# A three-pass decoder layer: one load for four input tiles, recurrent state stepped over 128 tokens instead of 64, and order offsets per program part

### What is the reference?

```python
xn = rmsnorm(x, norm_mix_w)
z = xn @ w_in                                   # -> q, f, i, og, u, v, gate_a, gate_b
fg = lb + (1.0 - lb) * sigmoid(f_pre)           # forget gate
q, k, log_f, v = silu(q_pre), 1.0 - fg, log(fg), i_in
# per head, S is 128 x 128; the reference works in chunks of c = 64 tokens:
def step(S, blk):
    qb, kb, vb, gb = blk
    b = cumsum(gb)                              # log decay within the chunk
    o_inter = (qb * exp(b)) @ S
    scores = causal sum over k of qb * kb * exp(b_t - b_s)
    o = o_inter + scores @ vb
    S = exp(b_end) * S + (kb * exp(b_end - b)).T @ vb
    return S, o
o_a = rmsnorm(o_rec * sigmoid(og), hgrn_norm_w)
# branch B (a causal 128x128 mixing of u, v), the gated merge, a convolutional FFN
# and a per-layer embedding follow
```

### Which lines change?

The x of quarters 1 to 3 comes in one transfer of 2 MB, not four of 512 KB. The scan's pattern is made on the chip by two memsets, so the first table of constants is smaller (144 columns instead of 656), and it is issued ahead of x. The first quarter's last square is split between ScalarE and VectorE; its normalised copy is stored only after the weights, whose loads wait for the second x tile instead of the fourth. The state is stepped over 128 tokens: keys and queries of the two halves of 64 are brought to one reference point by three multiplies of 256 elements on GpSimd for each head and quarter, and there are 4 steps a quarter. The factor 1-f is no longer made by an operation of its own: tanh gets the opposite sign, the factor's logarithm goes into the bias of the second exponential, and k comes out of one `scalar_tensor_tensor`. Offsets in a table `ORDER`, by program part and engine, are added to `prio` in passes 1 and 2. A few durations in the scheduler's cost model are changed too.

```diff
+ORDER = {
+    "T01": 200, "T30": -40, "T33": -20, ("T00", "pool"): -300, ("T01", "dve"): -300, ("T10", "dve"): 200,
...
+}
...
-        o.prio = o.idx + shift + self.prio_shift
-        o.pkt = min(16384 if eng == "pool" else 8192, max(512, dma // P))
+        o.prio = o.idx + shift + self.prio_shift + ORDER.get(self.part, 0) + ORDER.get((self.part, eng), 0)
+        o.part = self.part
+        o.pkt = min(16384, max(512, dma // P))
...
-    pQT = L.pool(512, BF16, 5); pKT = L.pool(512, BF16, 3); pKH = L.pool(512, BF16, 5); pSC = L.pool(512, BF16, 5)
-    pG = L.pool(512, F32, 2); pT = L.pool(512, F32, 3); pSB = L.pool(512, BF16, 8)
+    pQT = L.pool(512, BF16, 3); pQ2 = L.pool(512, BF16, 6, nsub=2); pKT = L.pool(1024, BF16, 3, nsub=2); pKH = L.pool(512, BF16, 6); pSC = L.pool(512, BF16, 6)
+    pG = L.pool(512, F32, 2); pT = L.pool(512, F32, 3); pSB = L.pool(512, BF16, 5)
...
+        if u in (1, 2, 3):
+            four = [pXT.new() for _ in range(4)]
+            whole = g.arena[:, four[0].lo // 4:four[3].hi // 4]
+            x_loads.append(E.load(whole, r2(src), four, P * nt * 32, extra=gate))
...
+            if u == 0 and k2 == 3:
+                E.act(sqv[:, 0], xv_[:, 0], AF.Square, [x], [(sq, 0)], psum=False)
+                E.tt(sqv[:, 1], xv_[:, 1], xv_[:, 1], ALU.mult, [x], [(sq, 1)])
+            else:
+                E.act(sqv, xv_, AF.Square, [x], [sq], psum=False)
...
-        E.store(d_xn[u].ap, xn[:, 0:8 * nt], [xn], P * 2048 * n, [d_xn[u]])
+        xn_stores.append((d_xn[u], xn, nt))
+        if u != 0:
+            store_xn()
...
-    ld(early, c_early, P * 656 * 4, shift=40)
-    ld(identb, c_identb, 32768, shift=40)
+    E.memset(scan_.ap, 1.0, [scan_])
+    E.memset(scan_.ap.rearrange("p (c s) -> p c s", s=32)[:, :, 0:1], 0.0, [scan_])
+    ld(early, c_early, P * 144 * 4, shift=-40)
...
-                  extra=[x_loads[1 if h == 0 else 3]])
+                  extra=[x_loads[1]])
...
-        prev.append(wload(t, t.ap, r2(w_in[bi]), 2 * 1024 * 1024, extra=[x_loads[3]]))
+        prev.append(wload(t, t.ap, r2(w_in[bi]), 2 * 1024 * 1024, extra=[x_loads[1]]))
...
-    X1_GATE = prev[-3]
+    X1_GATE = prev[5]
+    store_xn([W_LAST])
...
-            E.act(tf.ap, p.f(), AF.Tanh, [p], [tf], scale=0.5)
-            k = pK.new()
-            E.ts(k.ap, tf.ap, nhoml(h), homl(h), ALU.mult, ALU.add, [tf, lbt], [k], rate=2.0)
-            E.act(tf.ap, tf.ap, AF.Ln, [tf, lbt], [tf], scale=homl(h), bias=omh(h), psum=False)
+            E.act(tf.ap, p.f(), AF.Tanh, [p], [tf], scale=-0.5)
+            lf = pK.new()
+            E.act(lf.ap, tf.ap, AF.Ln, [tf, lbt], [lf], scale=nhoml(h), bias=omh(h), psum=False)
...
+            E.act(gh, gh, AF.Exp, [(ge, h)], [(ge, h)], psum=False)
+            gh2 = gh.rearrange("p (i e) -> p i e", e=2)
+            gabh = gab[:, h * 4:h * 4 + 4]
+            E.tt(gabh, gh2[:, :, 0], gh2[:, :, 1], ALU.mult, [(ge, h)], [(gab, h)], eng="pool")
...
-            E.act(R[:, 1:513], R[:, 1:513], AF.Exp, [R], [R], scale=-1.0, psum=False)
+            E.act(R[:, 1:513], R[:, 1:513], AF.Exp, [R, lnh], [R], scale=-1.0, bias=lnh[:, h:h + 1], psum=False)
...
-            E.tt(kt.ap, k.ap, R[:, 1:513], ALU.mult, [k, R], [kt])
+            E.stt(ktw, tr_, 1.0, Rv, ALU.add, ALU.mult, [tf, R], [(kt, 0)]).dur = 960.0
+            E.tt(kt3[:, :, 1, :], kt3[:, :, 0, :], gh2[:, :, 1:2].broadcast_to([P, 4, 64]), ALU.mult,
+                 [(kt, 0), (ge, h)], [(kt, 1)], eng="pool")
+            q2 = pQ2.new()
+            E.tt(v2(q2.ap)[:, :, 0, :], v2(qt.ap)[:, :, 0, :], gh2[:, :, 0:1].broadcast_to([P, 4, 64]), ALU.mult,
+                 [qt, (ge, h)], [(q2, 0)], eng="pool")
+            E.tt(v2(q2.ap)[:, :, 1, :], v2(qt.ap)[:, :, 1, :], gabh.unsqueeze(2).broadcast_to([P, 4, 64]), ALU.mult,
+                 [qt, (gab, h)], [(q2, 1)], eng="pool")
...
+            E.trs([(p.b(i * P, (i + 1) * P), kt[:, i * 256 + 64:i * 256 + 192], identb.ap) for i in range(4)],
...
-        for c in range(8):
...
+        for i in range(4):
+            E.mms([(p.f(h * P, (h + 1) * P), ks[h][:, i * P:(i + 1) * P], vts[i][:, h * P:(h + 1) * P], True, True)
+                   for h in range(4)], ks + [vts[i]], [p])
...
+                E.tt(h4(G.ap), h4(T_prev[0].ap), gabv[:, i, :].unsqueeze(2).broadcast_to([P, 4, P]), ALU.mult,
+                     [T_prev[0], gab], [G], eng="pool")
+                E.tt(T.ap, G.ap, p.f(), ALU.add, [G, p], [T])
+                E.act(sb.ap, T_prev[0].ap, AF.Copy, [T_prev[0]], [sb], psum=False)
```

More of the change, by code:

```diff
@@ L41 @@
         AF.Ln: frozenset(("log",))}
+ORDER = {
[17 rows of a table added]
+}
 class Op:
     __slots__ = ("idx", "eng", "fn", "deps", "dur", "tset", "dma", "is_out", "ps", "nd", "succ",
-                 "ready", "start", "end", "tok", "prio", "pkt", "left")
+                 "ready", "start", "end", "tok", "prio", "pkt", "left", "part")
 class Tile:
@@ L148, in __init__ @@
         self.prio_shift = 0
+        self.part = None
     def place(self, lo, size, cols, dt, nsub):
@@ L529, in tt @@
         n = _free(out)
-        dur = (n + 151) / 0.96 if eng == "dve" else 200 + 2.1 * n
+        dur = (n + 151) / 0.96 if eng == "dve" else (200 + 2.1 * n if n != 256 else 820.0)
         if op == ALU.pow:
@@ L614, in _build @@
     c_identb = din("c_identb", [P, P], BF16)
-    c_early = din("c_early", [P, 16 + 512 + P])
+    c_early = din("c_early", [P, 16 + P])
     c_late = din("c_late", [P, 4 + 8 + 16 + P + 512 + 1024])
@@ L657, in _build @@
     pXT = L.pool(1024, F32, 4)
-    pSQX = L.pool(1024, BF16, 2)
-    early = L.one(16 + 512 + P, F32)
-    onesb = L.one(P, BF16); lbt = L.one(12, F32)
+    pSQX = L.pool(1024, BF16, 2, nsub=2)
+    early = L.one(16 + P, F32); scan_ = L.one(512, F32)
+    onesb = L.one(P, BF16); lbt = L.one(12, F32); lnh = L.one(4, F32)
     lnc = L.one(8, F32); masks = L.one(P, F32)
@@ L693, in _build @@
     nwc = lambda i: cconv[:, 8 * NJ + 8 * (i - 1):8 * NJ + 8 * i]
-    scanp = early[:, 16:528]
-    maskp = early[:, 528:528 + P]
+    scanp = scan_.ap
+    maskp = early[:, 16:16 + P]
     r2 = lambda ap: ap.rearrange("p a b -> p (a b)")
@@ L703, in norm_in @@
         src = xsT if u == "s" else xpT[u]
[L704 to L708, removed]
+        if u in (1, 2, 3):
+            four = [pXT.new() for _ in range(4)]
+            whole = g.arena[:, four[0].lo // 4:four[3].hi // 4]
+            assert four[3].hi - four[0].lo == 16384
+            x_loads.append(E.load(whole, r2(src), four, P * nt * 32, extra=gate))
+            xts = [(x, x.ap.rearrange("p (k t) -> p k t", k=2)) for x in four]
+        else:
+            for k2 in range(4):
+                x = pXT.new()
+                xv_ = x[:, 0:2 * nt].rearrange("p (k t) -> p k t", k=2)
+                x_loads.append(E.load(xv_, src[:, k2 * 2:(k2 + 1) * 2, :], [x], P * nt * 8, extra=gate))
+                xts.append((x, xv_))
         xn = (pXNS if u == "s" else pXN).new()
@@ L720, in norm_in @@
         E.act(rs[:, 0:nt], p.f(0, nt), AF.Ln, [p, epsc], [rs], scale=1.0 / D, bias=epsc[:, 0:1])
-        E.act(rs[:, 0:nt], rs[:, 0:nt], AF.Exp, [rs], [rs], scale=-0.5, psum=False)
+        rs_ops.append(E.act(rs[:, 0:nt], rs[:, 0:nt], AF.Exp, [rs], [rs], scale=-0.5, psum=False))
         for k in range(8):
@@ L725, in norm_in, with store_xn @@
                   [x, early, rs], [(xn, k)])
-        E.store(d_xn[u].ap, xn[:, 0:8 * nt], [xn], P * 2048 * n, [d_xn[u]])
+        xn_stores.append((d_xn[u], xn, nt))
+        if u != 0:
+            store_xn()
         return xn, xv
     x_loads = []
+    rs_ops = []
+    xn_stores = []
+    def store_xn(extra=()):
+        d, xn, nt = xn_stores.pop(0)
+        E.load(d.ap, xn[:, 0:8 * nt], [d], P * 16 * nt, reads=[xn], extra=extra)
     E.memset(epsc[:, 0:1], EPS, [epsc])
@@ L733, in _build @@
     E.memset(onesb.ap, 1.0, [onesb])
-    ld(early, c_early, P * 656 * 4, shift=40)
-    ld(identb, c_identb, 32768, shift=40)
+    E.memset(scan_.ap, 1.0, [scan_])
+    E.memset(scan_.ap.rearrange("p (c s) -> p c s", s=32)[:, :, 0:1], 0.0, [scan_])
+    E.act(epsc[:, 2:3], epsc[:, 0:1], AF.Ln, [epsc], [epsc])
+    ld(early, c_early, P * 144 * 4, shift=-40)
     xns = {0: norm_in(0)}
@@ L750, in _build @@
         v = t.ap.rearrange("p (k n) -> p k n", n=512)
-        prev.append(wload(t, t.ap, r2(w_in[bi]), 2 * 1024 * 1024, extra=[x_loads[3]]))
+        prev.append(wload(t, t.ap, r2(w_in[bi]), 2 * 1024 * 1024, extra=[x_loads[1]]))
         wv[n] = (v, t)
     W_LAST = prev[-1]
-    X1_GATE = prev[-3]
+    X1_GATE = prev[5]
+    store_xn([W_LAST])
+    ld(identb, c_identb, 32768, extra=[prev[0]], shift=-200)
     E.tt(lbt[:, 0:4], early[:, 0:4], early[:, 4:8], ALU.subtract, [early], [lbt])
-    E.act(lbt[:, 0:4], lbt[:, 0:4], AF.Tanh, [lbt], [lbt], scale=0.5)
+    E.act(lbt[:, 0:4], lbt[:, 0:4], AF.Tanh, [lbt], [lbt], scale=0.5).deps.add(rs_ops[0])
     E.ts(lbt[:, 4:8], lbt[:, 0:4], 0.25, -0.25, ALU.mult, ALU.add, [lbt], [lbt])
@@ L759, in _build @@
```

(89 more changed lines are left out.)

10 lines of the change are left out of this document (3 added, 7 removed), and 16 rows, old and new, of the table ORDER.

### What does the profiler show before the change?

The page is one execution under the profiler, slowest core; times in us unless marked ns, Lnnn a source line. Parts: engine busy times, 40 slices in busy tenths (PEclk is TensorE's granted clock), DMA queues, the critical chain, the costliest instruction groups (busy, mean ns, idle before and its releaser), DMA issues.

```text
span 1090.9 us, 19952 instructions; the slowest of 8 cores (1085.2 to 1090.9 us)
## 1 busy us (share of the span) xinstructions
PE 1033.8 (95%) x5666; PEld 492.4 (45%) x5666; DVE 689.7 (63%) x1128; ACT 558.3 (51%) x1070; POOL 432.0 (40%) x579
## 2 busy tenths in 40 slices
PE   4969989899999999999999999999999999999995
PEld 1424454354444445643444444555444444444442
DVE  2667767878445654554888888999897333323333
ACT  3758777484432442232667767888766222222223
POOL 1033344536224833231544444655533333333332
PEclk9999999999999999999999999999999999999998
DMA  9943152469965787946791113950566455363422
GB/s 182 186 122 138 62 170 78 146 131 194 230 214 198 206 269 127 229 165 137 173 190 40 56 52 87 158 115 21 149 196 174 135 175 149 101 193 102 102 68 68
DMA packets 80795, 155.24 MB, mean 142 GB/s; under 512 B 40240, under 2 KB 47152, under 8 KB 77360
## 3 DMA queue, kind: packets, MB, share of 16 engines
q1 hardware_dynamic: 71616, 118.25, 34.0%
q0 software_dynamic: 9072, 35.72, 20.4%
HBM read 129.91 MB, written 51.10 MB: 166 GB/s over the span
## 4 chain that ended last, share of the span: by engine, by line
PE 80%; DVE 6%; DMA 4%; ACT 3%; issue 3%; POOL 3%; DVEq 0%; SPq 0%; POOLq 0%; ACTq 0%
PE bank L583 80%; DMA arena<-xpT 2%; ACT arena L525 2%; DVE arena L548 2%; DVE arena L533 2%; POOL arena L533 2%; ACT L525 1%; POOL arena L554 1%; DMA arena<-st_h 1%; DVE arena L564 1%; PE bank L581 1%; DVE arena L542 0%; DMA arena<-v_lnw 0%; DMA o_hs<-arena 0%; PE bank L591 0%
## 5 line engine op out<-in xcount | busy, mean ns | idle before, releaser
L583 PE MATMUL bank<-arena 128*128 128x512 bf16 (+2 forms) x5334 | 1022.2, 353 | 38.9 <-ACT arena L525 19.0
L583 PEld LDWEIGHTS bank<-arena 128*128 128x128 bf16 (+1 forms) x5334 | 476.8, 98 | 569.3 <-issue 71.2
L533 POOL TENSOR_TENSOR arena<-arena 128x512 bf16<-128x512 f32 (+7 forms) x412 | 361.7, 884 | 372.9 <-DVE arena L548 171.2
L548 DVE SCALAR_TENSOR_TENSOR arena<-bank,arena 128x511 f32<-128x511 f32 (+3 forms) x502 | 317.2, 658 | 62.1 <-PE bank L583 23.0
L525 ACT ACTIVATE arena<-arena 128x512 f32<-128x512 f32 (+8 forms) x318 | 213.2, 689 | 244.2 <-DVE arena L533 96.8
L525 ACT ACTIVATE arena<-bank,arena 128x512 f32<-128x512 f32 (+1 forms) x264 | 183.7, 703 | 102.8 <-PE bank L583 101.0
L525 ACT ACTIVATE arena<-bank 128x2 f32<-128x2 f32 (+5 forms) x404 | 140.6, 357 | 163.4 <-PE bank L583 125.0
L533 DVE TENSOR_TENSOR arena<-arena,bank 128x512 f32<-128x512 f32 (+1 forms) x121 | 78.7, 658 | 128.0 <-PE bank L583 115.5
L548 DVE SCALAR_TENSOR_TENSOR arena<-arena 128x512 f32<-128x512 f32 (+5 forms) x112 | 94.9, 868 | 79.2 <-ACT arena L525 67.6
L548 DVE SCALAR_TENSOR_TENSOR arena<-arena,bank 128x512 f32<-128x512 f32 (+2 forms) x108 | 70.2, 655 | 72.3 <-ACT arena L525 44.7
L540 POOL TENSOR_SCALAR arena<-arena 128x1 f32<-128x1 f32 x68 | 19.7, 289 | 144.8 <-ACT arena L525 139.5
(11 more groups left out here) (22 smaller groups left out, 70.8 us busy)
## 6 DMA issues: line engine op xcount, KB each, us to landing
arena<-w_up POOLq DMA_DIRECT2D x22, 512.0 KB, 9.4
d_g<-arena SPq DMA_DIRECT2D x20, 512.0 KB, 3.1
arena<-d_g SPq DMA_DIRECT2D x20, 512.0 KB, 7.3
arena<-xpT SPq DMA_DIRECT2D x16, 512.0 KB, 7.0
arena<-w_in POOLq DMA_DIRECT2D x8, 1024.0 KB, 17.1
arena<-xp SPq DMA_DIRECT2D x16, 512.0 KB, 8.3
d_h<-arena SPq DMA_DIRECT2D x16, 512.0 KB, 6.4
arena<-d_h SPq DMA_DIRECT2D x16, 512.0 KB, 4.1
```

The source lines that it names most:

```text
L533: return self.g.op(eng, lambda e: e.tensor_tensor(out=_rv(out), in0=_rv(a), in1=_rv(b), op=op), reads, writes, dur)
L548: return self.g.op("dve", lambda e: e.scalar_tensor_tensor(out=_rv(out), in0=_rv(a), scalar=s, in1=_rv(b), op0=op0, op1=op1), reads, write ...
L583: r = e.matmul(_rv(out), l, rh, start=st, stop=sp)
```

### What were the times without the change?

| | before |
|---|---|
| time, median of 3 runs | 1098.25 us (1096.87 to 1106.23) |
| the profiled execution's own time | 1092.47 us |
| span of the profiled core, core 0 | 1090.9 us (cores 1085.2 to 1090.9) |
| TensorE busy | 1033.8 us, 95% |
| VectorE busy | 689.7 us, 63% |
| ScalarE busy | 558.3 us, 51% |
| GpSimd busy | 432.0 us, 40% |
| mean granted clock of TensorE, core 0 | 0.989 |

### What was predicted before the run?

The prediction took TensorE to bound the kernel as a whole, with holes in pass 1 made by other engines and transfers. Its terms, 6 + 2 + 5 + 2 - 1 = 14 us, gave 1084 us, range 1073 to 1096 us.

### Did it help?

Run time went down by 3.0%.

The changed kernel takes 1067.64 us (median of 4 runs, 1066.40 to 1069.39), against 1098.25 us before on the same chip. The ratio is 0.9703, with a 95% interval of 0.9644 to 0.9762. By the medians that is 30.6 us; by the ratio, which goes by means, it is 33 us, because one of the three runs before took 1106.23 us. The forecast was 14 us. A fourth run of the kernel before took 1257.18 us; such runs in a slower state, which most of the kernels here have, are left out of all comparisons.

A forecast was written before the change was run, and what follows sets the result against it.

The forecast's parts named there:

- the new order: Instruction order in the stage where VectorE and ScalarE often hold up TensorE: 2 us gained.
- the forecast's other 12 us: Terms besides order: 6 us for x and clock, 2 at the start, 5 for halved state steps, less 1 for GpSimd.
- x lands some 5 us earlier: Pass 1, second quarter: late store and smaller constants clear transfers, so x lands some 5 us earlier.
- The hole behind it: Pass 1, 54 to 82 us: TensorE's wait shrinks by some 5 us, with about 1 us of clock.
- The transfers and constants: Pass 1: 6 us from earlier x and clock, 2 us at the start.
- 2 of them at the start: First 27 us: the earlier weight gate and the split square may give 2 us.
- The recurrence: Pass 1: halved state steps and no 1-f operations remove VectorE and ScalarE work, mostly hidden; 5 us gained.
- 22 us less of VectorE: Halved state steps and dropped 1-f operations take 22 us of VectorE work away, most of it hidden.
- The GpSimd multiplies: 48 added multiplies of 256 elements, estimated 0.8 us each, together 38 us; GpSimd gains about 19 us net.
- lengthening each head's path: The added GpSimd multiplies lengthen each head's path to its transposes: 1 us taken off the gain.
- the forecast's way to a slower kernel: GpSimd multiplies end each head's waits, net 19 us on path, hole stays: about 1112 us; slower by over 1%: 0.07.

### Why the direction was right and the size wrong

**The main cause.** The gain of 3% (1098.25 to 1067.64 us, ratio 0.9703) hangs on the order in which the instructions are issued. With the table of offsets emptied and all else changed, the kernel took 1095.36 us, a ratio of 0.9997 to the kernel before. The forecast counted 2 us for "the new order", of 14 in all; the offsets are worth 25 to 32 us (by the ratios of the two kernels that have them all, 0.9772 with the state's buffer moved and 0.9703 for the changed kernel). That is the step that failed, and with it the range of 1073 to 1096 us. The forecast also had no term for what the new recurrence could do to the order where two passes meet: the new transfers alone gained 10 us (ratio 0.9907), and the recurrence on top of them lost these again, by one store that was issued too late. So the right direction was in part luck: the forecast's other 12 us came to nothing without the offsets.

**Where the offsets gain.** Three parts were told apart, and they add up to about 28 us. The first two come from the entries of the table that name parts of pass 1, the third from those of pass 2.

- About 10 us at the joint of pass 1 and pass 2. Without offsets the store of the final state was issued 0.2 us behind two weight loads of 2 MB each, took 32.2 us to land where it takes 12.3 us ahead of them in the changed kernel, and held GpSimd for 27.1 us (slowest core), because pass 2's first merge tile lies over the stored buffer; TensorE stood still for 12.5 us, and the clock in that stretch was 0.76. With nothing but that buffer moved, the ratio went from 0.9997 to 0.9904. With pass 1's offsets the store goes out 1.9 us ahead of the loads.
- About 12 us in pass 1. Keeping only the entries that name pass 2, with the buffer moved, gave 1080.30 us; adding those of pass 1 gave 1068.44 us. Between 54 and 109 us TensorE works 49 us with pass 1's entries and 45 us with pass 2's, at a clock of 1.00 instead of 0.94 (core 0).
- About 6 us in pass 2 (1074.47 us without its entries, 1068.44 us with them), where a wait of 2.5 us for GpSimd's merge goes away; where the other 3 to 4 us lie is not shown.

The Trainium skill, page "DMA: Bandwidth & Descriptors", section "Issuing engines are not separate DMA queues", says that transfers started by different engines run on the same 16 DMA engines and interleave. The traces agree as far as they go: the small store goes out on SyncE's queue and the weights on GpSimd's, and it still lands after 11.8 to 13.8 us ahead of the weights and after 17.3 to 32.2 us behind them, over all cores of all kernels.

**The rest of the forecast, step by step.**

- "x lands some 5 us earlier" by the smaller constants and the late store: wrong. It landed at 59.5 us instead of 60.2. The hole behind it still shrank by the 5 us and more, from 18.15 to 24.32 us of TensorE's work in 28, because the normalisation ended 7 us sooner and other work was at hand. What made it sooner, by the timelines, was the order on ScalarE: the table load ahead of the normalisation's logarithm came at 64.97 us and not, behind other work, at 72.12. The new transfers alone, without offsets, did most of this (66.71 us, and 22.34 us of TensorE's work).
- The transfers and constants, counted with 8 us, 2 of them at the start: the size was about right. Alone, without offsets, they gave a ratio of 0.9907, 10 us. A part of it stands in the hole behind x, as forecast, if not for its reason. The first quarter's result came no sooner (98.2 us against 96.0), the last quarter's did (270.4 against 279.4 us). The start itself got worse: 10.95 us of TensorE in the first 27 us of the changed kernel, where 12.95 were.
- The recurrence, counted with 5 us: alone, without offsets, it gave 0.9976, 2.6 us, with the late store at the joint inside. On top of the transfers it gave nothing even with the late store made harmless, 0.9904 against 0.9907 (each known to 0.2 to 0.4%). Its 22 us less of VectorE were 11, mostly since the operations that write bf16, k's among them, took 57.2 us instead of 48.7. One part of it does gain: with 1-f made by its own VectorE operation again, the kernel without offsets was 0.58%, 6.4 us, slower. So the 128-token step as such seems to bring no time in that order, for all the steps that it saves; that is worked out from these runs, and the step was not run alone.
- The GpSimd multiplies, 0.8 us each by estimate, took 0.83 us. For lengthening each head's path 1 us was taken off; TensorE's waits for GpSimd in the first 300 us, none before, came to 4.9 us in 4 waits. So they did not end every head's waits, which was the forecast's way to a slower kernel of 1112 us. What did take the gain away, in the kernel without offsets, was the late store, which the forecast did not see.

**What stays open.** Whether the same gain could be had by offsets on the old recurrence was not tried. Nor is it shown which of the 88 entries for pass 1 does the work, nor that the late store alone would cost the changed kernel so much: with it issued behind the weights the kernel took 1083.98 us, 16 us more by the medians, but GpSimd and ScalarE then also took up work that waited for other late transfers.

### What carries over to other kernels?

Where a scheduler orders instructions by a model, a change that takes work away also reshuffles everything after it, and may lose more at a far joint than it gains where it acts: run it with and without its order before crediting the work. A small store whose buffer is soon written over belongs ahead of the bulk loads, or in a buffer that the next stage does not need; ask of every buffer at the joint of two stages which transfer must land before it may be written. Price a change of order by the idle time and the low clock that it can reach in the stage, here some 28 us, and not as a remainder.

### What did the runs show of the hardware?

The time of a small transfer depends on what was issued shortly before it on another queue: over all cores and kernels the same 256 KB store landed in 11.8 to 13.8 us when issued 1.8 to 2.3 us ahead of two loads of 2 MB, in 24.8 to 32.2 us when issued 0.2 us behind them, and in 17.3 to 28.9 us when issued 3 to 10 us behind. The cost of TensorE's holes is more than their length: in the 28 us with the 12.5 us hole the granted clock was 0.76, that is, it was for part of the time at the lower of its two levels, 1.2 and not 2.4 GHz, after TensorE had stood still.
